# Gate columns beside attention and state space: three whole units a tile in place of nine thirds

## Chip, cores and metric

The kernel runs on one core of one Trainium2 chip. The metric is the device time of one execution in microseconds. An execution on a core has five engines with queues of their own (TensorE for matrix products, VectorE, ScalarE, GpSimd, SyncE), which meet only at semaphores.

## The reference

One inference step of a hybrid decoder layer for a prompt of 1024 tokens and 64 sample tokens. All of it starts from one input projection of the normalised rows, of which the last 2048 columns are the two per-channel gates:

```python
xn = _rms_norm(x, norm1_w)
u = xn @ w_in
q, k, v, z, xbc, dt_raw, g_a, g_s = jnp.split(u, offs, axis=-1)
...
y_attn, new_kv = _attn_branch(q, k, v, kv_bufs)
y_ssd, new_conv, new_ssm = _ssd_branch(z, xbc, dt_raw, ...)
merged = (jax.nn.sigmoid(g_a + b_gate[0]) * (y_attn @ w_attn_br)
          + jax.nn.sigmoid(g_s + b_gate[1]) * (y_ssd @ w_ssd_br))
h = x + merged @ w_out
...
h = h + _hier_moe(hn, ...).reshape(b, L, D_MODEL)
```

The attention branch is dilated attention in three groups of four heads: scores `q k^T`, a mask, a row maximum, an exponential, and `p v`. The state-space branch works in chunks of 128 tokens: within a chunk `y = (cb * decay) @ xdt`, and between chunks a state `h` that each chunk reads and then updates.

## The kernel before

The program is a row of phases with a barrier of all engines between them: projection, attention of the prompt, attention of the samples, state space of the prompt, state space of the samples, merge, output and router, experts, combination. The 2048 gate columns of the projection are not computed in the projection phase. They are spread as filling work over two later phases: eight blocks of 128 columns in the attention of the prompt (`phase_attention_prompt`, line 596) and eight in the state space of the prompt (`phase_ssd_prompt`, line 1328). Both phases have eight tiles of 128 tokens, and one block of gate columns goes with each tile.

`GateTiles` (line 520 and on) holds this work. For tile `n`, `split` (line 547, VectorE) makes a high and a low part of the weights, and `multiply` (line 560, TensorE) multiplies them with the rows, whose high and low parts lie in SBUF. The 1088 tokens are three chunks of 384, 384 and 320 columns. A chunk takes 8 steps of the contraction with 3 matmuls each, 24 matmuls into one PSUM accumulator. There are two accumulators, used in turn. Each chunk is cut into three pieces (`PIECES`): 9, 9 and 6 matmuls. So pieces 0 to 2 are the first chunk, 3 to 5 the second, 6 to 8 the third. At its first piece a chunk waits for the split weights of its tile and for its accumulator to be free. After its last piece ScalarE adds the bias and stores (`store`, line 578).

Where the pieces stand is written out by hand in the TensorE programs, and each engine works through its own program in order:

- Attention, `work` at line 873. For each of the three head groups g: `scores(t, u, g)` (line 833, 8 matmuls into the one score buffer `p_s`), then pieces 0, 1, and 2 with 3. Scores of the next group wait until VectorE has read the score buffer (`mask_scores`, line 731: two additions of the mask, a signal, a reduction at line 747, and the small scaling `c_nmx` at line 749). ScalarE takes the exponential (line 785). Then for each g `outputs` (line 845): transposes of the probabilities (line 856), transposes of the next tile's q and k (`turn_qk`, line 826), one piece (4, 5 or 7), a wait for VectorE's copies of the transposed probabilities (line 756), and the product with v (line 868). Pieces 6 and 8 follow `outputs` of groups 1 and 2. A wide group has 8 transposes and 16 products, a narrow one 4 and 8. Odd tiles have two wide groups, even ones one. GpSimd rotates q and k of a later tile (lines 705 to 708).
- State space, loop at line 1598. `sums_between(n, q)` (line 1561) for q = 0 to 3 writes into two buffers, so q = 2 and 3 wait for ScalarE's exponentials of q = 0 and 1 (line 1519). `from_state` and `to_state` (lines 1572, 1580) read and update the state for one half g, `within` (line 1588) is the product inside the chunk. `from_state(n, 1)` waits for VectorE to have read the outputs of half 0 (lines 1472 and 1474). `misc` (line 1548) prepares the next tile. VectorE splits the gate weights of the next tile at the end of a tile (lines 556 and 558).

Of the kernel before, what the change touches and what calls it, by code (L numbers as in the profile page):

```python
# [50 lines left out]
def bc(ap, shape):  # L51
    return ap.broadcast_to(shape)
# [543 lines left out]
def phase_attention_prompt(nc, T, sem):  # L596


    with ExitStack() as ctx:
# [47 lines left out]
        def tiles(eng, body):  # L647

            for t in range(8):
                body(t, t % 2, t // 2, more=t < 7)  # L650

        KV_DMAS = [4, 6]
        gates = GateTiles(nc, T, sem, ctx, "c", 0)
        turned_before = lambda t, g: t // 2 * 9 + ((2, 3, 4), (6, 8, 9))[t % 2][g]
        with nc.Block() as block:
            @block.sync
            def _(sp):
                for dst, src in ((ident[:, :], T["ident"]), (rotary[:, :, :, :], T["rotary"])):
                    sp.dma_start(dst, src).then_inc(s_const, 16)

                def load_qk(t, u, j):
                    sp.wait_ge(s_rot, t * 3 + START)
                    for g in range(3):
                        for p0, n, r in rows(g, j, u):
                            sp.dma_start(qk[p0:p0 + n, u, g, :, :],
                                         T["u_tm"][r, 0:2 * AW].rearrange("r (a c) -> r a c", a=2)[:, :, g * GW:(g + 1) * GW]
                                         ).then_inc(s_in[u][g], 16)

                def work(t, u, j, more=True):
                    if more:  # L670
                        load_qk(t + 1, 1 - u, j + u)
                        gates.load(sp, t + 2)
                    sp.wait_ge(s_kv[u], j * (16 * KV_DMAS[u]) + START)
                    sp.wait_ge(s_free, t + 1)
                    for g in range(3):
                        for p0, n, r in rows(g, j, u):
                            c0 = 2 * AW + g * GW
                            sp.dma_start(v[p0:p0 + n, u, g, :], T["u_tm"][r, c0:c0 + GW]).then_inc(s_v[u][g], 16)
                load_qk(0, 0, 0)
                gates.load(sp, 0)  # L680
                for dst, src in ((mask_even[:, :, :], T["mask_even"]), (mask_odd[:, :], T["mask_odd"]), (mask_half[:, :], T["mask_half"])):
                    sp.dma_start(dst, src).then_inc(s_masks, 16)
                gates.load_bias(sp)
                gates.load(sp, 1)
                sp.wait_ge(s_zero, 1)
                tiles(sp, work)
# [134 lines left out]
            @block.tensor  # L821
            def _(pe):
                pe.wait_ge(s_const, 32)
                pe.wait_ge(s_zero, 1)

                def turn_qk(t, u, g):
                    pe.wait_ge(s_rot, t * 3 + (g + 1 + START))
                    pe.wait_ge(s_qke, t * 3 + (g + START))
                    for i in range(4):
                        last = nc.tensor.transpose(p_qk[:, i, :], rot[:, u, g, i // 2, (i % 2) * 128:(i % 2 + 1) * 128], ident[:, :])  # L830
                    last.then_inc(s_qkt, 1)

                def scores(t, u, g):
                    wide = g == 0 or (g == 1 and u == 1)
                    pe.wait_ge(s_qke, t * 3 + (g + 1 + START))
                    pe.wait_ge(s_sce, t * 3 + (g + START))
                    for hp in range(2):
                        for h in range(2):
                            q = qT[64 * h:64 * h + 64, g, hp, :]
                            k = (kT[64 * h:64 * h + 64, g, hp, :, :].rearrange("p a b -> p (a b)") if wide  # L840
                                 else kT[64 * h:64 * h + 64, g, hp, u, :])
                            last = nc.tensor.matmul(p_s[h][:, hp, 0:256 if wide else 128], q, k, start=True, stop=True)
                    last.then_inc(s_sc, 1)

                def outputs(t, u, j, g, more):
                    wide = g == 0 or (g == 1 and u == 1)
                    n = 8 if wide else 4
                    pe.wait_ge(s_p, t * 3 + (g + 1 + START))
                    for i in range(n // 4):
                        k = (0, 2, 3 if u == 0 else 4)[g] + i  # L850

                        first = u == 0 and k == 0
                        pe.wait_ge(s_pte, j * 9 + ((0, 4)[u] + k + 1 + first))
                        for c in range(4):
                            h, w = (2 * i + c // 2, c % 2) if wide else (c, 0)
                            last = nc.tensor.transpose(p_t[((0, 4)[u] + k) % 2][:, c, :],
                                                       S[:, g, h, w * 128:(w + 1) * 128], ident[:, :])
                        last.then_inc(s_pt, 1)
                    if more:
                        turn_qk(t + 1, 1 - u, g)  # L860
                    gates.multiply(pe, t, (((4,), (5,), (7,))[g]))
                    pe.wait_ge(s_pte, j * 9 + ((0, 4)[u] + (0, 2, 3 if u == 0 else 4)[g] + n // 4 + 2))
                    pe.wait_ge(s_oe, t * 3 + (g + START))
                    pe.wait_ge(s_v[u][g], (j + 1) * (16 if g < 2 else 32))
                    slots = (u,) if not wide else ((0, 1))
                    for h in range(HG):
                        for w, slot in enumerate(slots):
                            last = nc.tensor.matmul(p_o[:, h * HD:(h + 1) * HD], PT[:, g, h, w, :],
                                                    v[:, slot, g, h * HD:(h + 1) * HD],
                                                    start=(w == 0), stop=(w == len(slots) - 1))  # L870
                    last.then_inc(s_o, 1)

                def work(t, u, j, more=True):
                    for g in range(3):
                        scores(t, u, g)
                        gates.multiply(pe, t, ((0,), (1,), (2, 3))[g])
                    for g in range(3):
                        outputs(t, u, j, g, more)
                        gates.multiply(pe, t, ((), (6,), (8,))[g])

                    pe.drain()
                    pe.sem_inc(s_free, 1)
                for g in range(3):
                    turn_qk(0, 0, g)
                tiles(pe, work)


# [440 lines left out]
def phase_ssd_prompt(nc, T, sem):  # L1328


    with ExitStack() as ctx:
# [11 lines left out]
        NQ = 4  # L1343
# [18 lines left out]
        gates = GateTiles(nc, T, sem, ctx, "e", GATE_TILES)  # L1362
# [21 lines left out]
        with nc.Block() as block:  # L1384
# [162 lines left out]
            def _(pe):  # L1547
# [13 lines left out]
                def sums_between(n, q):  # L1561
                    u = n % 2
                    if q >= 2:
                        pe.wait_ge(s_E, n * NQ + (q - 1))
                    for i in range(4):
                        h = 4 * q + i
                        nc.tensor.matmul(p_al[q % 2][:, i, :], ident_b[:, :], future_b[:, :], start=True, stop=False)
                        last = nc.tensor.matmul(p_al[q % 2][:, i, :], bc(da[:, u, h:h + 1], [128, 128]), upto[:, :],
                                                start=False, stop=True)
                    last.then_inc(s_al, 1)  # L1570
# [26 lines left out]
                pe.wait_ge(s_prep, 1)  # L1597
                misc(0)
                for n in range(N):
                    sums_between(n, 0)  # L1600
                    sums_between(n, 1)
                    gates.multiply(pe, n, (0, 1))
                    sums_between(n, 2)
                    gates.multiply(pe, n, (2,))
                    sums_between(n, 3)
                    gates.multiply(pe, n, (3,))
                    from_state(n, 0)
                    to_state(n, 0)
                    gates.multiply(pe, n, (4,))
                    within(n, 0)  # L1610
                    gates.multiply(pe, n, (5,))
                    from_state(n, 1)
                    to_state(n, 1)
                    gates.multiply(pe, n, (6,))
                    within(n, 1)
                    if n + 1 < N:
                        misc(n + 1)
                    gates.multiply(pe, n, (7, 8))
                pe.wait_ge(s_ste, 2 * N)
                pe.wait_ge(s_E, NQ * N)  # L1620
                for i in range(pairs):
# [1576 lines left out]
```

## Time and profile before

| | us |
|---|---|
| median of 3 runs | 2391.5 |
| lowest, highest | 2382.8, 2393.7 |
| profiled execution, its own time | 2383.8 |
| its span | 2381.8 |
| TensorE busy in the span | 1991.8 (84%) |
| VectorE busy | 1209.8 (51%) |
| ScalarE busy | 804.6 (34%) |
| GpSimd busy | 358.9 (15%) |

The attention of the prompt lies at about 466 to 665 us of the span, the state space of the prompt at about 925 to 1165 us. In the rows below "PE" is TensorE's matmuls, "PEld" its weight loads, "DVE" VectorE, "ACT" ScalarE, "POOL" GpSimd. Matmuls are pipelined, so one row's duration overlaps the next row; what a matmul costs in a stream is the distance from one start to the next. "PEclk" is the clock granted to TensorE, where 1.00 is 2.4 GHz and 0.50 is 1.2 GHz.

### The profile page before, as it was taken

The page shows a single profiled execution, that of the slowest core. Times are in us where ns is not written, and L with a number is a line of the kernel's source. Part 1 is how long each engine was busy: PE and PEld are TensorE (multiplying, and loading weights), DVE is VectorE, ACT ScalarE, POOL GpSimd, SP SyncE. Part 2 cuts the span into 40 slices and gives each one's busy share as a digit, 9 for nine tenths or more (in the row PEclk, how much of TensorE's full clock was granted, in tenths as well). Part 3 has the DMA queues.
Part 4 walks back from the last instruction along what each step waited for, and adds up shares of the span by engine and source line. Part 5 has one row for each costly group of instructions (what it writes and reads, how often), then busy time and mean ns, then how long its engine had stood idle before and what let it go on. Part 6 is the DMA issues. An engine that isn't in the chain of part 4 may idle for free. (4 is left out here: it accounts for less than half of the span.)

```text
span 2381.8 us, 29579 instructions
## 1 busy us (share of the span) xinstructions
PE 1991.8 (84%) x11817; PEld 1775.9 (75%) x11817; DVE 1209.8 (51%) x1224; ACT 804.6 (34%) x1152; POOL 358.9 (15%) x367
## 2 busy tenths in 40 slices
PE   7999999599959998999773797893399999999950
PEld 7999999588859997788632796773288888888840
DVE  5244333165632202555434455223289888888836
ACT  4211111043412301222203211110277777777722
POOL 0000000354340002000023000000411111111104
PEclk9999999799988977999885898885699999999985
DMA  6345553544275534222216644224399999999937
GB/s 214 112 153 172 188 176 123 175 134 136 87 181 142 157 98 135 90 87 87 70 59 204 219 120 153 82 89 163 108 396 406 407 402 407 406 406 402 403 125 273
DMA packets 209612, 472.99 MB, mean 199 GB/s; under 512 B 34873, under 2 KB 166233, under 8 KB 196420
## 3 DMA queue, kind: packets, MB, share of 16 engines
q1 hardware_dynamic: 140628, 318.63, 37.7%
q10 hardware_dynamic: 52224, 78.89, 9.3%
q0 software_dynamic: 16624, 73.57, 9.2%
q8 instruction: 95, 1.56, 0.3%
q14 instruction: 41, 0.34, 0.0%
HBM read 376.12 MB, written 121.93 MB: 209 GB/s over the span
## 5 line engine op out<-in xcount | busy, mean ns | idle before, releaser
L2697 DVE TENSOR_TENSOR k_w_lo<-expert_raw,k_w_hi 128x4096 fp32r<-128x4096 f32 x96 | 424.2, 4420 | 113.7 <-ACT k_w_hi L2649 113.7
L2649 ACT CAST k_w_hi<-expert_raw 128x4096 fp32r<-128x4096 f32 x96 | 348.5, 3633 | 148.2 <-PE k_pu L74 60.0
L72 PE MATMUL a_acc<-a_w_hi,x_hi 128*128 128x256 f32 x648 | 185.9, 287 | 0.0
L73 PE MATMUL a_acc<-a_w_lo,x_hi 128*128 128x256 f32 x648 | 184.0, 284 | 0.0
L74 PE MATMUL a_acc<-a_w_hi,x_lo 128*128 128x256 f32 x648 | 183.8, 284 | 0.0
L72 PEld LDWEIGHTS a_acc<-a_w_hi,x_hi 128*128 128x128 f32 x648 | 125.0, 193 | 0.1
L73 PEld LDWEIGHTS a_acc<-a_w_lo,x_hi 128*128 128x128 f32 x648 | 125.0, 193 | 0.0
L74 PEld LDWEIGHTS a_acc<-a_w_hi,x_lo 128*128 128x128 f32 x648 | 124.9, 193 | 0.0
L937 PE MATMUL d_z_acc<-d_z_w_hi,x_hi 128*128 128x256 f32 x288 | 98.7, 343 | 22.4 <-DVE d_z_w_lo L923 21.0
L72 PE MATMUL k_po<-k_w_hi,k_h_hi 128*128 128x512 f32 x256 | 102.4, 400 | 10.6 <-DVE k_h_lo L2718 10.6
L72 PE MATMUL k_pg<-k_w_hi,k_x_hi 128*128 128x512 f32 x256 | 102.6, 401 | 5.0 <-DVE k_x_lo L2702 5.0
L72 PE MATMUL k_pu<-k_w_hi,k_x_hi 128*128 128x512 f32 x256 | 104.1, 407 | 0.0
L74 PE MATMUL k_pg<-k_w_hi,k_x_lo 128*128 128x512 f32 x256 | 102.5, 400 | 0.0
L73 PE MATMUL k_pg<-k_w_lo,k_x_hi 128*128 128x512 f32 x256 | 102.2, 399 | 0.0
L73 PE MATMUL k_po<-k_w_lo,k_h_hi 128*128 128x512 f32 x256 | 102.0, 399 | 0.0
L74 PE MATMUL k_po<-k_w_hi,k_h_lo 128*128 128x512 f32 x256 | 102.0, 398 | 0.0
L73 PE MATMUL k_pu<-k_w_lo,k_x_hi 128*128 128x512 f32 x256 | 101.1, 395 | 0.0
L74 PE MATMUL k_pu<-k_w_hi,k_x_lo 128*128 128x512 f32 x256 | 101.0, 395 | 0.0
L2638 POOL DMA_INDIRECT k_rows<-scratch_hn,k_ids x32 | 71.4, 2230 | 192.5 <-DMA k_ids<-scratch_ids 192.5
L74 PE MATMUL a_acc<-x_hi,a_w_lo 128*128 128x384 f32 (+1 forms) x288 | 94.0, 326 | 0.0
L72 PE MATMUL a_acc<-x_hi,a_w_hi 128*128 128x384 f32 (+1 forms) x288 | 93.9, 326 | 0.0
L73 PE MATMUL a_acc<-x_lo,a_w_hi 128*128 128x384 f32 (+1 forms) x288 | 93.9, 326 | 0.0
(425 smaller groups left out, 4932.6 us busy)
## 6 DMA issues: line engine op xcount, KB each, us to landing
expert_raw<-in_w_expert_gate SPq DMA_DIRECT2D x32, 2048.0 KB, 9.8
expert_raw<-in_w_expert_up SPq DMA_DIRECT2D x32, 2048.0 KB, 11.5
expert_raw<-in_w_expert_down SPq DMA_DIRECT2D x32, 2048.0 KB, 11.2
scratch_o_moe<-k_out ACTq DMA_DIRECT2D x32, 512.0 KB, 11.5
a_w<-in_w_in SPq DMA_DIRECT2D x15, 1024.0 KB, 7.3
scratch_u_tm<-h ACTq DMA_DIRECT2D x81, 128.0 KB, 1.9
scratch_o_moe<-h_zeros POOLq DMA_DIRECT2D x2, 4096.0 KB, 20.9
out_s_kv<-in_cache_kv_w POOLq DMA_DIRECT2D x8, 1008.0 KB, 8.3
```

Of the source, the lines that this page charges most:

```text
L72: nc.tensor.matmul(out, one_pass(a_hi), one_pass(b_hi), start=(i == 0), stop=False)
L73: nc.tensor.matmul(out, one_pass(a_hi), one_pass(b_lo), start=False, stop=False)
L74: last = nc.tensor.matmul(out, one_pass(a_lo), one_pass(b_hi), start=False, stop=(i == n - 1))
L937: self.nc.tensor.matmul(out, one_pass(x_hi), one_pass(w_hi), start=(k == 0), stop=False)
L2638: pool.indirect_dma_start(out=rows[:, u, :], out_offset=None, in_=T["hn"], in_offset=bass.IndirectOffsetOnAxis(ap=ids[:, u:u + 1], axis=0) ...
L2649: nc.scalar.copy(one_pass(w_hi[:, kind, :]), raw[:, c % NRAW, :]).then_inc(s_hi, 1)
L2697: nc.vector.tensor_tensor(one_pass(w_lo[:, kind, :]), raw[:, c % NRAW, :], w_hi[:, kind, :], ALU.subtract).then_inc(s_lo, 1)
```

## The change

The pieces stand as whole chunks, at three places of a tile. The matmuls, their number, and their order within a chunk are the same. In attention the first chunk follows the scores of the third group, the second stands in `outputs` of group 1 (after the transposes, before the product with v), and the third at the end of the tile. In the state space the first chunk follows all four `sums_between`, the second follows `to_state(n, 0)`, the third stands at the end of the tile as pieces 7 and 8 did.

```diff
@@ attention, outputs
-                    gates.multiply(pe, t, (((4,), (5,), (7,))[g]))
+                    gates.multiply(pe, t, ((), (3, 4, 5), ())[g])
@@ attention, work
                     for g in range(3):
                         scores(t, u, g)
-                        gates.multiply(pe, t, ((0,), (1,), (2, 3))[g])
+                        gates.multiply(pe, t, ((), (), (0, 1, 2))[g])
                     for g in range(3):
                         outputs(t, u, j, g, more)
-                        gates.multiply(pe, t, ((), (6,), (8,))[g])
+                        gates.multiply(pe, t, ((), (), (6, 7, 8))[g])
@@ state space
-                    sums_between(n, 0)
-                    sums_between(n, 1)
-                    gates.multiply(pe, n, (0, 1))
-                    sums_between(n, 2)
-                    gates.multiply(pe, n, (2,))
-                    sums_between(n, 3)
-                    gates.multiply(pe, n, (3,))
+                    for q in range(NQ):
+                        sums_between(n, q)
+                    gates.multiply(pe, n, (0, 1, 2))
                     from_state(n, 0)
                     to_state(n, 0)
-                    gates.multiply(pe, n, (4,))
+                    gates.multiply(pe, n, (3, 4, 5))
                     within(n, 0)
-                    gates.multiply(pe, n, (5,))
                     from_state(n, 1)
                     to_state(n, 1)
-                    gates.multiply(pe, n, (6,))
                     within(n, 1)
                     if n + 1 < N:
                         misc(n + 1)
-                    gates.multiply(pe, n, (7, 8))
+                    gates.multiply(pe, n, (6, 7, 8))
```

## Rows read from the trace of the kernel before

**Rows 1.** Windows over both phases: busy us of each engine, granted clock, DMA.

```profile
466.00:665.00 199.00, 183.58 (x1292) 167.56 (x1292) 116.46 (x195) 71.21 (x265) 89.19 (x88) 0.98 0.39 115
925.00:1165.00 240.00, 214.59 (x1352) 190.33 (x1352) 128.26 (x163) 52.19 (x177) 29.18 (x26) 0.95 0.33 104
```

**Rows 2.** Timeline of TensorE, attention, an odd tile: start us, us, instruction, idle before.

```profile
545.13 1.14 PE L842 MATMUL c_ps<-c_kT,c_qT 64*128 64x256 f32 x8 [0.26 <-issue]
...
551.64 0.71 PE L842 MATMUL c_ps<-c_kT,c_qT 64*128 64x128 f32 x8 [0.74 <-DVEq L745]
552.29 0.44 PE L572 MATMUL c_gate_acc<-x_hi,c_gate_w_hi 128*128 128x384 f32 x1
...
554.99 1.04 PE L856 MATMUL c_pt<-c_ident,h 128*128 128x128 f32 x8
...
556.22 0.42 PE L572 MATMUL c_gate_acc<-x_hi,c_gate_w_hi 128*128 128x384 f32 x1
...
557.99 2.00 PE L868 MATMUL c_po<-c_v,h 128*128 128x64 f32 x16
559.83 1.05 PE L856 MATMUL c_pt<-c_ident,h 128*128 128x128 f32 x8
```

**Rows 3.** Timeline of TensorE, attention, the even tile after it and the next start.

```profile
569.85 1.14 PE L842 MATMUL c_ps<-c_kT,c_qT 64*128 64x256 f32 x8 [0.26 <-issue]
...
582.70 2.00 PE L868 MATMUL c_po<-c_v,h 128*128 128x64 f32 x16 [0.49 <-DVE h L756]
...
593.06 1.14 PE L842 MATMUL c_ps<-c_kT,c_qT 64*128 64x256 f32 x8 [0.26 <-issue]
```

**Rows 4.** Timeline of VectorE, attention: the odd tile of rows 2, and the last tile.

```profile
546.37 1.29 DVE L743 TENSOR_TENSOR h<-c_ps,mask_odd 128x512 f32<-128x512 f32 x2 [3.64 <-PE c_ps L842]
...
549.08 1.20 DVE L749 TENSOR_SCALAR c_nmx<-c_mx 128x4 f32<-128x4 f32 x1
...
560.48 1.29 DVE L756 COPY h<-c_pt 128x512 f32<-128x512 f32 x2 [1.87 <-PE c_pt L856]
...
645.16 0.17 DVE L749 TENSOR_SCALAR c_nmx<-c_mx 128x4 f32<-128x4 f32 x1
```

**Rows 5.** Timeline of GpSimd, attention, beside rows 4, and its next start.

```profile
548.96 1.29 POOL L708 TENSOR_TENSOR c_rot<-h 128x512 f32<-128x512 f32 x1
...
566.63 1.43 POOL L705 TENSOR_TENSOR h<-c_qk,c_rotary 128x256 f32<-128x256 f32 x2 [12.12 <-PE c_pqk L830]
```

**Rows 6.** Groups of VectorE in the attention: busy us, mean ns, idle before.

```profile
L749 DVE TENSOR_SCALAR c_nmx<-c_mx 128x4 f32<-128x4 f32 x24 | 15.5, 648 | 2.0
```

**Rows 7.** Timeline of TensorE, state space of the prompt, three tiles.

```profile
1017.49 0.23 PE L1567 MATMUL e_p_al<-e_future_b,e_ident_b 128*128 128x128 bf16 x1
...
1022.34 0.44 PE L572 MATMUL e_gate_acc<-x_hi,e_gate_w_hi 128*128 128x384 f32 x1 [2.02 <-DVE e_gate_w_lo L558]
...
1037.46 0.42 PE L572 MATMUL e_gate_acc<-x_hi,e_gate_w_hi 128*128 128x384 f32 x1
...
1039.23 1.12 PE L1578 MATMUL e_p_yo<-e_hT,e_bct 128*128 128x512 f32 x2 [0.47 <-DVEq L1475]
...
1052.10 0.45 PE L572 MATMUL e_gate_acc<-x_hi,e_gate_w_hi 128*128 128x384 f32 x1 [2.02 <-DVE e_gate_w_lo L558]
...
1080.29 0.44 PE L572 MATMUL e_gate_acc<-x_hi,e_gate_w_hi 128*128 128x384 f32 x1 [2.02 <-DVE e_gate_w_lo L558]
```

**Rows 8.** Timeline of ScalarE and VectorE, state space of the prompt.

```profile
1019.03 1.14 ACT L1519 ACTIVATE e_E<-e_p_al,e_nacs 128x128 f32<-128x128 f32 x4 [0.82 <-PE e_p_al L1568]
...
1038.46 0.69 DVE L1474 TENSOR_TENSOR e_y<-e_y,e_p_yd 128x512 f32<-128x512 f32 x1
```

**Rows 9.** Windows of 2 us (columns as rows 1), attention and state space.

```profile
550.00:552.00 2.00, 1.26 (x12) 0.96 (x12) 1.88 (x4) 1.63 (x7) 1.84 (x4) 1.00 0.00 0
1024.00:1026.00 2.00, 2.00 (x8) 2.00 (x7) 1.88 (x3) 0.00 (x0) 0.00 (x0) 0.50 0.23 57
```

**Rows 10.** Timeline of TensorE, attention of the samples, after an idle stretch.

```profile
703.67 0.55 PE L1256 MATMUL d_pkt<-d_ident,h 128*128 128x128 f32 x3 [2.70 <-ACT d_kT L1206]
```

## The prediction

> **What bounds the kernel now.** I read the windows over the two touched phases first. TensorE is busy 183.6 of 199 us in the attention and 214.6 of 240 us in the state space, VectorE little over half of either [rows 1]. The stretches that are not busy are the phases' entries and exits and a handful of short waits. So inside a tile both phases are bound by TensorE's own program: each tile lasts as long as its matmuls plus the gaps that nothing fills. Then I read TensorE's timeline for these gaps, and VectorE's, ScalarE's and GpSimd's for what would end a gap if the gate matmuls beside it were taken away. The gate matmuls are a fixed amount; they cost the same wherever they stand. What counts is which waits they cover. Phases are separated by barriers, so each phase's difference adds to the whole, and nothing downstream changes.
>
> An odd attention tile takes 569.85 - 545.13 = 24.7 us, an even one 593.06 - 569.85 = 23.2 us [rows 2, 3]. A state-space tile takes 1080.29 - 1052.10 = 28.2 us, or 1052.10 - 1022.34 = 29.8 us when the clock falls in it [rows 7].
>
> **Attention: gates no longer cover the masks.** Scores of group 0 start at 545.13; VectorE's two mask additions run 546.37 to 547.66, the reduction and the scaling until 550.28, the additions of group 1 follow, and scores of group 2 start at 551.64 [rows 2, 4]. This chain already sets the start of the third scores, because TensorE idles 0.74 us ahead of them. Taking the 18 gate matmuls of pieces 0 and 1 out of it makes it no earlier; TensorE idles in their place. A gate matmul of 384 columns costs 0.18 us with its restart (15 of them from 552.29 to 554.99), 0.175 in a long run. So 18 x 0.175 = 3.15 us of work comes back later in the tile.
>
> Now the rest of the odd tile. Third scores at 551.64, 0.65 us of them, then 24 gates at 0.18 = 4.3 us: the probabilities' transposes start at 556.6 (554.99 before). A copy starts 0.65 us after its transposes do and a pair of copies takes 1.29 us (559.83 against 560.48) [rows 2, 4]. Before, piece 4 covered this; now the product with v starts at 556.6 + 0.65 + 1.29 = 558.5, against 557.99, so 0.55 later. Group 1 keeps a cover. In group 2 piece 7 is gone as well: eight transposes fill 0.8 us (twelve take 554.99 to 556.22) of the 0.65 + 0.65 + 0.1 us until the one copy is there and seen, so 0.6 us opens. Fewer restarts of the gate stream give back 0.1 to 0.15. Odd tile: 3.15 + 0.55 + 0.6 - 0.1 = **+4.2 us**.
>
> In the even tile the product of group 0 already waits for VectorE at 582.70 [rows 3]; it stays there with 18 fewer gate matmuls done. 3.15 + 0.6 - 0.05 = **+3.7 us**. The last tile has no wait in it before and pays 4.6. Eight tiles: 4 x 3.7 + 3 x 4.2 + 4.6 = 32 us.
>
> Against that, VectorE's scaling takes 1.20 us instead of the 0.17 that it takes in the last tile, where GpSimd is done, since it ends together with a GpSimd operation that had just started (548.96 + 1.29 = 550.25, the scaling ends at 550.28) [rows 4, 5]. It stands in the chain to the third scores. GpSimd starts when the last transposes of q, k are done. The change puts the third chunk behind these, so GpSimd starts about 5.1 us ahead of the next tile and not 3.2 (566.63 against 569.85) [rows 3, 5]. Its pattern then lies about 2 us earlier under the scaling, at the first short operation of a turn. That should free some 0.9 us a tile, 6 us in seven tiles. The bounds are 0 (it meets another long operation) and 1.0 a tile. Over all 24 scalings the mean is 648 ns, so the collisions cost (648 - 170) x 24 = 11.5 us now [rows 6]; half of that leaving the chain is what 6 us means. I take most of it: **attention +27 us** (26 to 32).
>
> **Attention: the clock.** It stands at 1.00 through every tile now, also where TensorE is busy 1.26 us of 2 [rows 9]. After the change TensorE idles about 1.6 us, works 1.1, idles 1.9 to 2.8, works 0.7. The nearest rows: 2.02 us of idle ahead of the gates in the state space are followed by 0.50 in three of seven tiles (1024 to 1026 is one) [rows 7, 9], and a longer idle of 2.70 us in the samples' attention is followed by no fall [rows 10]. A fall costs 29.8 - 28.2 = 1.6 us. Bounds: no tile, 0; every tile, 8 x 1.6 = 13. I take four tiles, **+6 us**.
>
> The Trainium skill, TensorE: Matmul & The Clock Gate, section "HAM oscillation — how this bites in real kernels", advises a K-contiguous loop (every step of the contraction for one output before going on) so that TensorE stays at full clock. That speaks for whole units: by it attention would pay no fall and the sum would be 6 lower. The trace speaks against it here, as nine scattered pieces hold the clock at 1.00.
>
> **State space.** Before, TensorE reaches its gates 4.85 us after the tile's start and waits 2.02 us there for the split weights (1017.49, 1022.34) [rows 7]. The change puts sums 2 and 3 (2 x 1.3 us) into this hole. They wait for exponentials of sums 0 and 1: the first is done at 1020.17 [rows 8], 2.7 after the start, just as sums 1 end, and the second about as sums 2 end. Cost 0.1 us. The gates are then reached at 5.45 us, and the weights are there at 4.8 or earlier. Gain 1.9. After `within(n, 0)` piece 5 covered a part of the time in which VectorE reads the outputs: 1037.46 to 1039.23, VectorE done at 1039.15 [rows 7, 8]. All 1.77 us become idle and piece 5's 1.05 us of matmuls are paid elsewhere: +1.05. Four fewer restarts after small products give 0.3. The tile: -1.9 + 1.05 - 0.3 = **-1.1 us**. Seven tiles have the hole; the first has only the loss, +0.8. Together -6.9. The three falls of the clock go, -4.7, as their idle stretch goes; the new stretch of 1.77 us is nearly as long and lies between dense products. Bounds 0 and 7 falls; I take one, +1.6. **State space -10 us** (-12 to 0).
>
> Waits that move without price: ScalarE's store of each chunk is still behind the exponentials and ahead of the tile's end; VectorE's splits, the loads of SyncE and the transfers have the same order and no new wait. The store of the first chunk comes after the exponentials anyway, and the accumulator of chunk 1 is free a tile earlier.
>
> **The sum.** 27 + 6 - 6.9 - 3.1 = **+23 us**. The profiled execution, 2383.8, becomes 2407; it lies at the low end of the shown runs, whose median is 2391.5, from which the sum would be 2414.5. I put it between: **2411**.
>
> **The rivals.**
> 1. The forecast: attention loses more than state space gains. Chance 0.60, 2400 to 2424.
> 2. The clock falls in every attention tile and in most state-space tiles, and the scaling goes on meeting GpSimd: 32 + 13 - 6.9 + 3 = +41, 2429. For it: two idle stretches close together. Against it: the held clock of [rows 10]. Chance 0.18.
> 3. Attention's chain of masks gets looser than I take it, since GpSimd's stalls leave also the second scaling, and the clock holds: about 3 us a tile less the state space's 12, so +8 to +11, within 0.5%: about 2398. Chance 0.15.
> 4. Faster. The attention tile isn't set by TensorE at all but by VectorE with ScalarE and GpSimd, so that idle TensorE time is free; then only the state space's -10 to -12 counts: 2377. It decides if attention's tile grows by under 1.4 us. For it: the 0.74 us ahead of the third scores and the 0.49 ahead of the product wait for VectorE. Against it: these are all the waits that there are in a tile, 1.5 us of 24, and the work in the tile's second half is in TensorE's own order. Chance 0.07.
>
> That the change doesn't do what it says can't be: the order of TensorE's program is written out, and whole chunks meet only waits that they met before.
>
> Within 0.5% is about what a measurement of this kernel can tell from no change, here 12 us. Rival 4 is mostly faster (0.06). Rival 3 and the low edge of the forecast are same (0.18). The rest is slower (0.76). The range leaves out most of rival 4, the low edge of rival 3 and the high edge of rival 2: 2394 to 2433.
>
> **What would show it.** Right: attention's tiles at 27 to 28.5 us with TensorE idle between the scores of one tile for 3.5 us or more, released by VectorE; the state space's tiles at 27.1 us, with no wait for `e_gate_w_lo` and a wait of 1.8 us ahead of `from_state(n, 1)`; the scaling at line 749 shorter in its mean than 648 ns [rows 6]. Wrong: attention's tiles under 25.5 us, state-space tiles no shorter than 28.2, or the clock at 1.00 in all of attention (then 6 less) or at 0.50 in each tile (7 more). If neither phase moves as said and the total still does, the working is wrong.

## The result, and the profile after

| | before | changed |
|---|---|---|
| median of 4 runs | 2387.2 us | 2414.9 us |
| lowest, highest | 2363.6, 2393.7 | 2408.0, 2422.8 |
| span of the profiled execution | 2381.8 | 2420.7 |

The ratio is 1.0131 (95% interval 1.0088 to 1.0174). The changed kernel is slower by about 28 us by the medians and about 31 us by the ratio. The two profiled executions differ by 38.9 us in span.

Where the 38.9 us lie, each stretch read from the first and last TensorE start in it:

| stretch | before | changed | difference |
|---|---|---|---|
| up to the first scores | 471.3 | 470.6 | -0.6 |
| attention of the prompt, to the end of the last gate matmul | 192.7 | 234.5 | +41.8 |
| samples' attention, to the first `sums_between` | 268.9 | 269.2 | +0.3 |
| state space of the prompt, to the last transposes | 230.1 | 221.8 | -8.3 |
| the rest | 1218.9 | 1224.6 | +5.7 |

The rest is not touched by the change; in the eight experiments below, read from the same two marks, it lies between 1219.7 and 1225.9 whatever the kernel, so the 5.7 is taken as spread between executions.

The attention of before has a spread too, and it lies in the first tile. Three of the experiments (e2, e6 and e7) leave the attention as it is here and take 197.2, 197.0 and 197.2 us in it, not 192.7. Their other seven tiles repeat before's to 0.3 us, six of them to 0.1, but the first takes 30.1 us where before's takes 26.1. The granted clock goes with it. Both rows are windows of 1 us (columns as in [rows 1]), the first of before, the second of e6:

```profile
477.00:478.00 1.00, 1.00 (x11) 0.88 (x12) 0.92 (x2) 0.00 (x0) 0.97 (x1) 1.00 1.10 330
```

```profile
477.00:478.00 1.00, 1.00 (x9) 0.82 (x8) 0.22 (x1) 0.70 (x1) 0.84 (x2) 0.50 1.12 343
```

In before the half clock at the phase's entry ended by 474 us, in e6 only by 480, and there it fell once more for a while from 490. So some 4.4 of the +41.8 us are a lucky first tile in the one profiled execution of before. Against the 197.1 us of the other three, attention lost 37.4 us. With the state space's -8.3 that makes +29, which is what the whole times show (28 by the medians, 31 by the ratio).

The windows over the two phases answer to [rows 1] (same columns; the phases' marks have moved):

```profile
466.00:705.00 239.00, 199.49 (x1291) 184.99 (x1289) 109.00 (x195) 71.59 (x264) 88.18 (x88) 0.88 0.32 96
960.00:1215.00 255.00, 218.65 (x1395) 195.99 (x1393) 130.54 (x165) 57.63 (x183) 32.05 (x32) 0.93 0.34 108
```

In attention TensorE is busy 199.5 of 239 us where it was busy 183.6 of 199. So there are two things to explain: some 24 us more in which it does nothing, and 16 us more in which it does the same matmuls. The mean granted clock, 0.88 against 0.98, points to the second; e5 below tests it.

TensorE's timeline of an odd tile and the start of the even one behind it answers to [rows 2, 3]:

```profile
560.55 1.13 PE L842 MATMUL c_ps<-c_kT,c_qT 64*128 64x256 f32 x8 [0.26 <-issue]
563.26 1.13 PE L842 MATMUL c_ps<-c_kT,c_qT 64*128 64x256 f32 x8 [1.57 <-DVEq L745]
566.07 1.11 PE L842 MATMUL c_ps<-c_kT,c_qT 64*128 64x128 f32 x8 [1.68 <-DVEq L745]
567.11 0.69 PE L572 MATMUL c_gate_acc<-x_hi,c_gate_w_hi 128*128 128x384 f32 x1
568.24 0.52 PE L572 MATMUL c_gate_acc<-x_hi,c_gate_w_hi 128*128 128x384 f32 x1
...
589.98 1.14 PE L842 MATMUL c_ps<-c_kT,c_qT 64*128 64x256 f32 x8 [0.26 <-issue]
```

The scores now stand alone, with 1.57 and 1.68 us of idle time between them, which VectorE's signal after the masks ends. Behind the third scores a gate matmul lasts 0.52 us instead of 0.34, and the narrow scores 1.11 instead of 0.71. The tile takes 29.4 us (24.7 before). Windows over this place (columns as above) show the idle time and then the half clock; the last three are the same place of the even tile behind it:

```profile
564.00:566.00 2.00, 0.39 (x4) 0.00 (x0) 1.82 (x4) 1.23 (x5) 2.00 (x3) 1.00 0.00 0
566.00:568.00 2.00, 1.93 (x11) 1.73 (x12) 1.90 (x3) 1.09 (x6) 1.77 (x2) 0.56 0.03 8
568.00:570.00 2.00, 2.00 (x9) 2.00 (x8) 1.80 (x5) 2.00 (x8) 0.00 (x0) 0.59 0.41 108
...
594.00:596.00 2.00, 1.04 (x8) 0.96 (x8) 1.75 (x5) 1.81 (x7) 1.93 (x3) 0.50 0.00 0
596.00:598.00 2.00, 2.00 (x8) 1.89 (x7) 1.51 (x4) 1.93 (x11) 1.28 (x1) 0.50 0.00 0
598.00:600.00 2.00, 2.00 (x8) 2.00 (x7) 1.92 (x3) 1.86 (x11) 0.00 (x0) 0.50 0.70 213
```

In the odd tile the clock is back before 570 us, in the even one it stays low from 593 to 601. In the first tile the clock is low from the entry to 485 us; after it, it falls once in each of the seven tiles.

The waits of TensorE in attention (waiting for whom: us, times, longest), and the group of the scaling, which answers to [rows 6]:

```profile
PE c_ps L842 <- DVEq L745: 26.9, 16, 3.0
PE c_po L868 <- DVE h L756: 6.9, 15, 0.9
```

```profile
L749 DVE TENSOR_SCALAR c_nmx<-c_mx 128x4 f32<-128x4 f32 x24 | 7.1, 297 | 2.0
```

The wait for the masks was 4.2 us in the same view of before and is 26.9 now. The scaling fell from a mean of 648 ns to 297: in most tiles it is no longer held up beside a GpSimd operation.

In the state space the wait for the split weights is gone and the one ahead of `from_state(n, 1)`, 0.47 us before, is 1.57. These rows answer to [rows 7]:

```profile
1024.45 1.12 PE L1578 MATMUL e_p_yo<-e_hT,e_bct 128*128 128x512 f32 x2 [1.57 <-DVEq L1475]
...
1051.50 1.13 PE L1578 MATMUL e_p_yo<-e_hT,e_bct 128*128 128x512 f32 x2 [1.57 <-DVEq L1475]
...
1078.53 2.08 PE L1578 MATMUL e_p_yo<-e_hT,e_bct 128*128 128x512 f32 x2 [1.57 <-DVEq L1475]
...
1107.09 1.12 PE L1578 MATMUL e_p_yo<-e_hT,e_bct 128*128 128x512 f32 x2 [1.57 <-DVEq L1475]
```

A tile takes 1051.50 - 1024.45 = 27.05 us. The row at 1078.53 lasts 2.08 us where the others last 1.12: here the clock has fallen, and this tile takes 28.6. The first tile holds the phase's other fall (28.5 us).

### The profile page after: what moved, and what is told of

The parts are those of the page before. It is cut to its first block and busy times, and to the rows that moved or that the text cites. A ratio compares the mean times of both kernels' runs of the same rounds, so it can differ in the third digit from the quotient of the medians.

```text
span 2420.7 us, 29579 instructions
## 1 busy us (share of the span) xinstructions
PE 2010.0 (83%) x11817; PEld 1796.8 (74%) x11817; DVE 1202.1 (50%) x1224; ACT 806.9 (33%) x1152; POOL 359.8 (15%) x367
## 5 line engine op out<-in xcount | busy, mean ns | idle before, releaser
L72 PE MATMUL k_po<-k_w_hi,k_h_hi 128*128 128x512 f32 x256 | 102.4, 400 | 10.6 <-DVE k_h_lo L2712 10.6
```

The lines of the kernel that those rows point to most:

```text
L72: nc.tensor.matmul(out, one_pass(a_hi), one_pass(b_hi), start=(i == 0), stop=False)
```

## The experiments

All are compared by the stretch that they touch, from the same marks as in the table above. e1, e2, e7 and e8 were executed several times and have a ratio of whole times to before as well; e3 to e6 were executed once each, so of them only the stretches are read. Each stretch is that of one profiled execution. "More than before" means more than the 192.7 us of the table; for attention, some 4 us of each such difference can be the first tile. The theory: TensorE's program sets the length of both phases, so a gate matmul is worth the wait that it covers, and an idle stretch also costs clock. The rivals stand with each run.

### Each part alone

```diff
 # e1_attention_only: the attention lines of the change, state space as before
-                        gates.multiply(pe, t, ((0,), (1,), (2, 3))[g])
+                        gates.multiply(pe, t, ((), (), (0, 1, 2))[g])
...
 # e2_state_space_only: the state-space lines of the change, attention as before
-                    sums_between(n, 0)
-                    sums_between(n, 1)
-                    gates.multiply(pe, n, (0, 1))
...
+                    for q in range(NQ):
+                        sums_between(n, q)
+                    gates.multiply(pe, n, (0, 1, 2))
...
```

> Only the attention part of the change. Theory (TensorE bound, idle it no longer covers plus a fall of the clock in each tile): the attention of the prompt grows by 42 us from its first scores to its last gate matmul, as in the changed kernel, and the whole time by about as much, ratio near 1.017. Rival (the two parts act on each other, or the loss of the changed kernel lies elsewhere in the program): the whole grows by under 30 us.

> Only the state-space part of the change. Theory: the phase gets 8 us shorter, tiles of 27.1 us against 28.2, the wait for the split weights is gone and a wait of 1.6 us stands ahead of from_state(n, 1); whole time 5 to 10 us less, ratio 0.996 to 0.998. Rival (the gain in the state space seen in the changed kernel came only from where the clock happened to fall): tiles without a fall stay at 28.2 us and the whole is unchanged.

Measured: attention alone gives a ratio of 1.017 (1.010 to 1.024) and an attention of 235.7 us, 43.0 more than before. State space alone gives 0.9969 (0.9937 to 1.0002) and a phase of 221.6 us, 8.5 less; e1, e3 and e4, which leave the state space as before, show 229.8 to 230.1. So the parts are independent and opposite, and their sum, 34.5 us, is within 1 us of the 33.5 that the changed kernel shows in these stretches. The state space's gain is clear in its stretch, but the whole time resolves it only at the edge of the interval. The rival for e2 falls: its tiles without a fall of the clock take 27.0 us, not 28.2, and its phase is shorter by more than all three falls of before (4.7 us) could give, though it has two falls of its own.

### Which move in attention costs

```diff
 # e3_front_only: pieces 0 and 1 leave the scores, the rest stays
-                        gates.multiply(pe, t, ((0,), (1,), (2, 3))[g])
+                        gates.multiply(pe, t, ((), (), (0, 1, 2, 3))[g])
...
 # e4_back_only: pieces 0 to 3 stay, piece 4 to group 1, 6 to 8 to the end
-                    gates.multiply(pe, t, (((4,), (5,), (7,))[g]))
+                    gates.multiply(pe, t, ((), (4, 5), ())[g])
...
-                        gates.multiply(pe, t, ((), (6,), (8,))[g])
+                        gates.multiply(pe, t, ((), (), (6, 7, 8))[g])
```

> Attention only, and of it only the move of pieces 0 and 1 from between the scores to behind the third scores; pieces 4 to 8 stay where they were. Theory: the 18 matmuls that covered the masks are paid again, 3.15 us a tile, and the clock falls behind the idle stretches, 1.0 to 1.6 us a tile: attention +33 to +38 us. The scaling of line 749 goes on meeting GpSimd, mean about 650 ns. Rival (most of the loss is in the outputs part): attention +15 us or less.

> Attention only, and of it only the moves in the outputs part: piece 4 to group 1, piece 7 to the end; pieces 0 to 3 stay between the scores. Theory: product of group 0 waits 1.6 us more for VectorE's copies in place of piece 4, product of group 2 waits 0.4 to 0.6 us, and GpSimd's earlier start shortens the scaling, which takes away the 0.7 us ahead of the third scores: 1.3 to 2.1 us a tile, attention +10 to +17 us, clock at 1.00 throughout. Rival (the loss of the whole is in the front part alone, as VectorE's chain ends earlier): +5 us or less.

Measured: the front move alone makes attention 230.5 us, +37.8, at the upper edge of what was expected. The rows of an odd tile show why:

```profile
560.33 1.13 PE L842 MATMUL c_ps<-c_kT,c_qT 64*128 64x256 f32 x8 [1.57 <-DVEq L745]
564.07 1.22 PE L842 MATMUL c_ps<-c_kT,c_qT 64*128 64x128 f32 x8 [2.60 <-DVEq L745]
```

The second wait is 2.60 us and not 1.68, as the scaling still collides with GpSimd (its mean here is 622 ns). That fits what was said of GpSimd's place: not the scores set it, but what stands behind the last transposes of q and k.

The back move alone makes it 209.9 us, +17.2, just over the range given, or +12.8 and inside it against the 197.1 us that unchanged attention takes in e2, e6 and e7. But the range was met in part by another cause. Its third scores wait no more, and its scaling has a mean of 332 ns. Tiles in which the clock holds grow by 0.3 to 0.4 us (even, less than the 1.3 to 2.1 expected) and 1.3 to 1.7 us (odd). The rest is clock. In one odd tile the wait ahead of the product of group 0 is followed by a fall:

```profile
616.91 3.28 PE L868 MATMUL c_po<-c_v,h 128*128 128x64 f32 x16 [2.07 <-DVE h L756]
```

The product takes 3.28 us instead of 2.00, and the tile 29.7 instead of 24.9: 1.5 us as in the other odd tiles, and 3.3 for the fall. A shorter fall stands in an even tile (25.2 instead of 23.2). The clock at 1.00 throughout was wrong here. The first tile takes 31.3 us, 1.2 more than in the runs with unchanged attention.

Front and back alone add up to 55 us, the two together to 43. Some 4 us of that are the first tile of before, counted twice. The other 8 have two likely causes that no run separates: both moves put the clock down in the same tiles, and the back move frees the scaling that stands in the front's chain.

### The clock by itself

```diff
 # e5_filled: the changed kernel, with 9 gate matmuls of no use behind two of the scores
+    def idle_fill(self, pe, n):
+        ...
+        for k in range(3):
+            ...
+            for w, x in ((w_hi, x_hi), (w_hi, x_lo), (w_lo, x_hi)):
+                self.nc.tensor.matmul(self.acc[i % 2][:, 0:NCH], one_pass(w), one_pass(x), start=True, stop=True)
...
                     for g in range(3):
                         scores(t, u, g)
+                        if g < 2:
+                            gates.idle_fill(pe, t)
                         gates.multiply(pe, t, ((), (), (0, 1, 2))[g])
```

> The changed kernel with 9 extra gate matmuls of no use behind the scores of group 0 and 9 behind those of group 1 in each attention tile; they write into the accumulator of the first chunk before that chunk starts and overwrites it, so no result depends on them. They fill the idle stretches without taking work from elsewhere. Theory (a part of attention's loss is the clock, which falls behind these stretches): clock 1.00 in all tiles after the first, attention 12 to 15 us shorter than in the changed kernel, near 221 us of 234.5. Rival (the loss is the idle time alone, and the fall of the clock costs nothing since it falls in idle time): attention stays at 233 to 236 us.

Measured: attention takes 223.9 us, 10.6 less than in the changed kernel, though TensorE executes 144 matmuls more. The timeline of the odd tile and the start of the next:

```profile
558.34 1.14 PE L853 MATMUL c_ps<-c_kT,c_qT 64*128 64x256 f32 x8 [0.26 <-issue]
...
561.16 1.13 PE L853 MATMUL c_ps<-c_kT,c_qT 64*128 64x256 f32 x8
...
563.99 0.71 PE L853 MATMUL c_ps<-c_kT,c_qT 64*128 64x128 f32 x8
...
586.34 1.13 PE L853 MATMUL c_ps<-c_kT,c_qT 64*128 64x256 f32 x8 [0.26 <-issue]
```

and a window over the place where the changed kernel was at 0.56:

```profile
564.00:566.00 2.00, 2.00 (x17) 1.88 (x17) 1.92 (x3) 1.02 (x6) 1.62 (x2) 1.00 0.00 0
```

Apart from the first tile the clock stays at 1.00. Odd tiles take 28.0 to 28.1 us and even ones 26.2. The scores start at nearly the same distances as in the changed kernel (2.8 and 2.8 us against 2.7 and 2.8), so VectorE's chain is untouched; what differs is the clock. Over the six tiles between the second and the eighth start the changed kernel takes 174.4 us and this one 162.8, so a fall costs 1.9 us in the mean. Tile by tile there are two sizes: 1.4 to 1.5 us in three tiles where the clock was back after some 3.5 us, such as 566 to 570, and 2.1 to 2.2 us in four where it stayed low for some 7, such as 593 to 601. e1, with the same attention as the changed kernel, has two short falls at 1.3 us and five long ones at 2.1 to 2.7, measured against e5_filled in the same way. The expected 12 to 15 us were missed by the first tile, which is 2.5 us longer than in the changed kernel; without it the difference is 13.1. The rival, a fall that costs nothing, is out.

### What the other phase can give

```diff
 # e6_keep_piece5: state space as changed, attention as before, but
-                    gates.multiply(pe, n, (3, 4, 5))
+                    gates.multiply(pe, n, (3, 4))
                     within(n, 0)
+                    gates.multiply(pe, n, (5,))
...
 # e7_two_pieces_there: the same with (3,) and then (4, 5)
...
 # e8_two_after_second: e7, and in attention
-                        gates.multiply(pe, t, ((0,), (1,), (2, 3))[g])
+                        gates.multiply(pe, t, ((0,), (1, 2), (3,))[g])
```

> Attention as before. State space as changed, but piece 5 stays behind within(n, 0). Theory: the wait ahead of from_state(n, 1) goes back from 1.6 to 0.5 us, tiles of 26.0 us against 27.1, phase 212 to 214 us against 222, no fall of the clock. Rival (VectorE's chain sets the tile once the weights' wait is gone): tiles stay at 27 us.

> As e6_keep_piece5, but pieces 4 and 5 stand behind within(n, 0), 15 matmuls or 2.7 us against the wait of 1.8. Theory: no wait ahead of from_state(n, 1), tiles of 25.5 us, phase 208 to 210 us against 230 before; the whole 18 to 22 us faster than before, ratio 0.991 to 0.993. Rival as in e6_keep_piece5.

> State space as e7_two_pieces_there. Attention as before, but piece 2 moves from behind the third scores to behind the second ones, so that 15 matmuls (2.6 us) cover the wait for VectorE's second masks, in which TensorE idled 0.7 us. Theory: the wait for DVE ahead of the third scores is gone, attention 3 to 5 us shorter than before; the whole 21 to 27 us faster than before. Rival (what is gained ahead of the third scores is lost ahead of the product of group 0, which waits for VectorE): attention unchanged within 2 us, whole as e7.

Measured: with piece 5 as cover the state space takes 211.1 us, with pieces 4 and 5 204.5 us, against 221.8 in the changed kernel and 230.1 before. Both are shorter than expected (212 to 214, 208 to 210). In both the clock does not fall again after the phase's entry. Tiles of e6 take 26.0 us, as said. In e7 no tile waits for VectorE; the only wait of TensorE in the phase is at its entry:

```profile
PE e_p_misc L1554 <- DMA e_bct<-scratch_xc_cm: 10.6, 1, 10.6
```

A tile takes 25.3 us (1001.92 and 1027.18 are the starts of `misc` in two neighbouring tiles):

```profile
1001.92 0.35 PE L1554 MATMUL e_p_misc<-e_da,e_upto 128*128 128x16 f32 x2
...
1027.18 0.35 PE L1554 MATMUL e_p_misc<-e_da,e_upto 128*128 128x16 f32 x2
```

The whole is faster than before, and so than the changed kernel: ratio to before 0.9883 (0.9832 to 0.9934), median 2360.3 us against 2384.5, 24 us less where 18 to 22 were expected. The move of piece 2 in e8 gives nothing: 0.9892 (0.9840 to 0.9944), attention 197.7 us where e7 has 197.2 and 3 to 5 us less were expected. The rival was right. The wait ahead of the third scores is gone, and the one ahead of the product has grown by more:

```profile
PE c_po L868 <- DVE h L756: 8.8, 7, 2.3
```

In e7 this wait is 2.9 us and the one ahead of the scores 4.3, together 7.2 against 8.8 here. Behind the first tile the attention of e8 is even 2.0 us longer than that of e7; one even tile, at 24.8 us instead of 23.2, holds a fall of the clock.

## Why the prediction came out as it did

- **What bounds the kernel: right.** Both phases moved with TensorE's gaps and its clock. Rival 4, an attention tile that another chain sets, asked for tiles that grow by less than 1.4 us; behind the first they grew by 4.7 to 5.8.
- **Idle time in attention: right, to a quarter of a microsecond.** The working gave tiles of 24.7 + 4.2 - 0.9 = 28.0 and 23.2 + 3.7 - 0.9 = 26.0 us at full clock. The changed kernel never shows them, as its clock always falls, but e5_filled does: 28.0 and 26.2. The openings ahead of the products of groups 0 and 2 measured 0.51 and 0.35 us in the odd tile, against 0.55 and 0.6.
- **GpSimd under the scaling: right.** The mean went from 648 to 297 ns. The third scores of an odd tile start 5.5 us after the first where they started 6.5 us after it, close to the 0.9 said. In e3, where piece 6 still stands ahead of the last transposes, the mean is 622 ns.
- **The clock in attention: the mechanism right, the size too small.** The prediction took 4 falls at 1.6 us, 6 us in all, with 13 as the upper bound. The clock fell in all seven tiles behind the first, and these falls cost 13 us (the changed kernel against e5_filled), which is the bound; in e1 they cost 15. The number of falls is the main miss. The price was 1.9 us in the mean and not 1.6: the falls of the state space from which 1.6 was taken are all short ones, and four of the seven here were long. Here the third scores too ran at half clock, not only gate matmuls. The row that spoke for a held clock, 2.70 us of idle time in the samples' attention [rows 10], was one stretch alone; here two stretches of about 1.6 us stand with 0.7 to 1.1 us of scores between them. The clock was also not at 1.00 through every tile before, as the prediction has it: in the first it was at 0.50 up to 474 us.
- **The state space: right.** Tiles of 27.05 us against 27.1 said, a wait of 1.57 ahead of `from_state(n, 1)` against 1.8, the phase 8.3 us shorter against 10. Inside the tiles two falls came instead of the one assumed, 1.4 to 1.5 us each. One reading was loose and did no harm: TensorE's gates started 4.85 us after the tile's start, and the wait of 2.02 us is inside these 4.85, not behind them.
- **The sum.** +23 was forecast. The two phases gave +33.5 in the profiled executions, of which 4.4 are the lucky first tile of before; the other 29 are 6 above the forecast. The clock's falls account for +7 of this and the state space for +1.7. The first tile takes back some: it was counted at +3.7, and came out 1.3 longer than in e2, e6 and e7. The whole time of 2414.9 lies only 4 us above the 2411. That it is 4 and not 6 is luck: the forecast started from 2388 and the median of before is now 2387.2, but the four executions of before range over 30 us.

Rival 2 put the whole at +41, with stalled scalings and falls in nearly all state-space tiles. Its clock in attention was what happened; the other two parts were not.

## What to carry over

Filling work laid between dependent steps is worth the wait that it covers, and only there. Before regrouping it, note for each piece how long the next step would wait without it: here 1.6 and 1.6 us between the scores for 3.15 us of matmuls, but 2.0 us ahead of gate pieces that could be filled with other products. Count the clock too. Two idle stretches of about 1.6 us close together put it down in all seven tiles behind the first, here and in e1, and cost about 2 us more; a single stretch put it down in 2 of 8 tiles at 1.57 us (state space, changed) and in 3 of 7 at 2.0 us (before). Two steps that wait for the same chain of another engine cannot both be helped by moving one cover from the second to the first: in e8 the wait only moved from the third scores to the product of group 0.

And look at the first tile of a phase before comparing two executions: here it alone differed by 4 us with the same code.

## What the runs showed of the hardware

The largest spread between executions has nothing to do with the change. It lies in the samples' attention, between the two phases, and goes with the clock. The same matmuls take 269 us there in the run of before, 261 to 269 us in the changed kernel and six of the experiments, and 248 us in e2_state_space_only and e6_keep_piece5. Windows over it (columns as above) read:

```profile
664.00:932.00 268.00, 231.56 (x1666) 228.74 (x1666) 52.01 (x83) 48.79 (x98) 31.70 (x60) 0.80 0.50 134
```

```profile
670.00:917.00 247.00, 211.30 (x1665) 208.51 (x1666) 51.98 (x83) 48.51 (x98) 32.22 (x61) 0.87 0.54 146
```

The first is of before, the second of e2. The busy times of VectorE, ScalarE and GpSimd are the same to 2%; the granted clock is 0.80 against 0.87. That is 21 us, two thirds of what the whole change costs, in a phase that no kernel here touches. It can make up most of the 34 us over which the whole times of before range (2363.6 to 2397.3 in all the runs), though only one of these executions was profiled. So the phases' own marks decide here, and the whole times only follow. In the state space these marks repeat to 0.3 us. In attention as before they repeat to 0.4 us behind the first tile, and in the changed attention the lengths of the falls differ (203.0 us in the changed kernel, 205.3 in e1). What puts an execution on one side or the other was not tried.
